# Meta values in four column tiles, and sums of the last two blocks on TensorE

**Profile.** The page is one execution under the profiler, slowest core; times in us unless marked ns, Lnnn a source line. Parts: engine busy times, 40 slices in busy tenths (PEclk is TensorE's granted clock), DMA queues, the critical chain, the costliest instruction groups (busy, mean ns, idle before and its releaser), DMA issues.

```text
span 1955.1 us, 50529 instructions; the slowest of 8 cores (1950.0 to 1955.1 us)
## 1 busy us (share of the span) xinstructions
PE 1884.9 (96%) x17960; PEld 1539.1 (79%) x17960; DVE 1329.5 (68%) x2239; ACT 1261.8 (65%) x2485; POOL 1006.9 (52%) x1144
## 2 busy tenths in 40 slices
PE   8899999998999999999999999999999999999995
PEld 7688889866777787777788979897677778777773
DVE  5875656686766666767676566568667667666776
ACT  5665455776677666778765544566667666767774
POOL 4849765843333333335583787667234333433553
PEclk9999999999999999999999999999899999999997
DMA  9423131512222222322131413132222222221112
GB/s 226 76 38 50 23 55 23 82 23 37 36 41 42 43 41 33 50 34 39 18 56 29 63 23 52 26 53 37 34 42 41 42 42 33 42 42 29 40 55 98
DMA packets 76535, 92.23 MB, mean 47 GB/s; under 512 B 41984, under 2 KB 44416, under 8 KB 74368
## 3 DMA queue, kind: packets, MB, share of 16 engines
q0 software_dynamic: 36288, 72.11, 23.5%
q1 hardware_dynamic: 40000, 16.89, 3.3%
HBM read 135.82 MB, written 8.39 MB: 74 GB/s over the span
## 4 chain that ended last, share of the span: by engine, by line
PE 89%; DVE 5%; issue 3%; ACT 2%; POOL 1%; DVEq 0%; ACTq 0%; POOLq 0%
PE ps L418 89%; DVE hnT L436 1%; DVE Y L441 1%; DVE h L441 1%; DVE SB L436 0%; DVE sz L436 0%; DVE Y L436 0%; ACT gs L430 0%; POOL SB L441 0%; DVE h L436 0%; ACT sqA L430 0%; POOL hnT L441 0%; ACT hnT L430 0%; ACT sg L430 0%; POOL SA L441 0%
## 5 line engine op out<-in xcount | busy, mean ns | idle before, releaser
L418 PE MATMUL ps<-hnT,W 128*128 128x256 bf16 (+1 forms) x9216 | 972.6, 262 | 14.0 <-DVE hnT L436 5.6
L418 PEld LDWEIGHTS ps<-hnT,W 128*128 128x128 bf16 x9216 | 823.1, 98 | 125.1 <-issue 23.8
L441 DVE TENSOR_TENSOR h<-h,ps 128x512 f32<-128x512 f32 (+2 forms) x576 | 361.5, 628 | 185.0 <-PE ps L418 173.0
L441 POOL TENSOR_TENSOR sz<-yt,rs 128x1024 bf16<-128x1024 f32 (+2 forms) x72 | 154.2, 2142 | 240.9 <-ACT rs L430 237.8
L418 PE MATMUL ps<-Y,W 128*128 128x256 bf16 (+2 forms) x2304 | 246.9, 263 | 13.4 <-DVE Y L441 11.1
L418 PE MATMUL ps<-W,hnT 128*128 128x512 bf16 x1088 | 255.6, 383 | 2.5 <-DVE sz L436 2.4
L418 PE MATMUL ps<-sz,W 128*128 128x256 bf16 (+2 forms) x2304 | 252.1, 262 | 3.5 <-DVE h L441 2.0
L418 PEld LDWEIGHTS ps<-Y,W 128*128 128x128 bf16 x2304 | 207.6, 99 | 39.7 <-issue 16.6
L418 PEld LDWEIGHTS ps<-sz,W 128*128 128x128 bf16 x2304 | 205.3, 98 | 29.3 <-issue 5.7
L441 POOL TENSOR_TENSOR o2s<-o 128x256 f32<-128x256 bf16 (+1 forms) x132 | 86.9, 658 | 245.7 <-ACT o L430 242.9
L430 ACT ACTIVATE Sb<-S,el 128x512 bf16<-128x512 f32 x256 | 177.7, 715 | 43.2 <-DVE S L436 29.6
(11 more groups left out here) (84 smaller groups left out, 2487.0 us busy)
## 6 DMA issues: line engine op xcount, KB each, us to landing
W<-wpack POOLq DMA_DIRECT2D x226, 256.0 KB, 4.8
h<-x POOLq DMA_DIRECT2D x7, 1024.0 KB, 36.9
out<-h SPq DMA_DIRECT2D x7, 1024.0 KB, 3.9
W<-wpack POOLq DMA_DIRECT2D x5, 512.0 KB, 18.5
kd<-ke SPq DMA_TRANSPOSE x144, 2.3
W<-wpack POOLq DMA_DIRECT2D x1, 1024.0 KB, 34.4
out<-h SPq DMA_DIRECT2D x2, 512.0 KB, 3.4
h<-x POOLq DMA_DIRECT2D x1, 576.0 KB, 7.1
```

What stands on the lines that cost most here:

```text
L418: ins = e.matmul(o_, lhsT=l_, rhs=r_, start=st, stop=sp_)
L441: P.op(eng, lambda e: e.tensor_tensor(out=out_, in0=a, in1=b, op=op), reads, writes, dve_dur(n) if eng == "dve" else n * 1.95 + 180.0, 60. ...
```

**Old kernel.**

| what | before |
|---|---|
| timed runs, us | 1956.59, 2295.76, 2296.57 |
| profiled execution, its own time | 1956.65 us |
| profiled execution, span of the slowest core | 1955.1 us |
| TensorE busy | 1884.9 us (96%) |
| VectorE, ScalarE, GpSimd busy | 1329.5, 1261.8, 1006.9 us |
| chain of waits that ended last | 89% on TensorE's matmuls, 5% on VectorE |
| granted TensorE clock, 1935 to 1940 us, 1940 to 1943 us, from 1943 us on | 1.00, 0.82, 0.50 |
| stores of 1024 KB and 512 KB, from issue to landing | 3.9 us, 3.4 us (median) |

**Reference program.**

```python
h = jnp.concatenate([meta (16 tokens), x (2048 tokens)], axis=1)
for i in range(4):
    h = h + mixer_i(rmsnorm(h, norm_i), ...)       # pool for i = 0, 2; GLA for i = 1, 3
return rmsnorm(h, final_norm)[:, 16:]

def rmsnorm(x, g):
    return x * rsqrt(mean(x * x, axis=-1) + EPS) * g

# GLA, 4 heads, dk = 256, dv = 512, per chunk; meta tokens are a chunk of their own
def step(S, inp):
    qb, kb, vb, lab = inp
    cum = jnp.cumsum(lab, axis=2)
    qe = qb * jnp.exp(cum)
    ke = kb * jnp.exp(-cum)
    att = where(mask, qe @ ke.T, 0.0)
    o = att @ vb + qe @ S
    g_tot = cum[:, :, -1]
    S_new = exp(g_tot) * S + (kb * exp(g_tot - cum)).T @ vb
    return S_new, o
o = o * rsqrt(mean(o * o, axis=-1) + EPS)           # per head
y = (o * head_norm) * silu(z)
return y @ w_out
```

**Modification.** The values of tile 0 are computed as four partial sums, each over a quarter of the 1024 channels, with a stationary tile of 32 token columns that goes to one of four column groups. The keys of tile 0 are copied four times side by side (`kem`, by GpSimd), so that the products over the partitions add the four partial sums; the mask for tile 0 has rows to match. In the last head of the last layer, for blocks 7 and 8, the row sums of the squared head output are taken by four matmuls with ones in place of two additions on GpSimd and one matmul. For the final norm of these two blocks TensorE multiplies the fp32 squares with fp32 ones directly, eight matmuls per block, in place of the additions and the split, which were on VectorE. Their stores are cut in two halves of four channel groups each, the first issued after four of the eight scaled writes. For block 8 the head's scaling is on VectorE in place of GpSimd. The durations that the scheduling model assumes for column-tiled matmuls change too, those of the low-rank gate projection among them.

```diff
@@ -296,6 +296,7 @@
     c = np.zeros((128, 512), np.float32)
+    c[:, 320:336] = np.tile(np.concatenate([np.triu(np.ones((16, 16), np.float32)), np.zeros((16, 16), np.float32)]), (4, 1))
     c[:, 0:128] = c[:, 128:256] = np.triu(np.ones((128, 128), np.float32))
@@ -310,6 +311,8 @@
 LZ = (1,)
+FT = NB - 2
+FB = NB - 2
 GROUPS = (1, 3, 2, 0)
@@ -348,6 +351,8 @@
     seg = sb("seg", [128, 512], BF16)
+    kem = sb("kem", [128, 2, 4, 32], BF16)
+    mtri = sb("mtri", [128, 16], BF16)
     ones = sb("ones", [128, 128], BF16)
@@ -388,7 +393,7 @@
         ("Y2", 30336, BF16, [128, 4, 256]), ("sz2", 30336, BF16, [128, 4, 256]),
-        ("U1", 32384, F32, [128, 4, 272]), ("yt", 32384, F32, [128, 4, 256]),
+        ("U1", 32384, F32, [128, 4, 272]), ("onesf", 0, F32, [128, 128]), ("sqT", 22144, F32, [128, 8, 128]), ("yt", 32384, F32, [128, 4, 256]),
         ("SA", 36736, F32, [128, 4, 272]), ("o2", 36736, BF16, [128, 4, 128]), ("o2s", 37760, F32, [128, 2, 128]),
@@ -407,10 +412,10 @@
 
-    def mm(reads, writes, lst):
+    def mm(reads, writes, lst, side=1):
         dur = 0.0
         for o_, l_, r_, st, sp_ in lst:
-            dur += max(28.0, free_n(r_) / 2.4 + 2.5)
+            dur += max(28.0, (free_n(r_) / 2.4 + 2.5) / side)
 
@@ -587,17 +593,22 @@
 
-    def norm1(bi, eng="pool", after=None):
+    def norm1(bi, eng="pool", after=None, direct=False):
         tiles, c0, n = BLOCKS[bi]
...
         qa = sqA[:, :, 0:n].rearrange("p k (a m) -> p k a m", a=2)
+        if direct and bi == NB - 1:
+            act([hb[bi]], [A["sqT"]], T["sqT"][:], hB[bi][:, :, :], AF.Square)
+            return
         op = act([hb[bi]], [b_sqA], sqA[:, :, 0:n], hB[bi][:, 0:4, :], AF.Square)
...
         act([hb[bi]], hts, hf, hB[bi][:, 4:8, :].rearrange("p k (a m) -> p k a m", a=2), AF.Square)
+        if direct:
+            return
         tt(eng, [b_sqA] + hts, hts, hf, qa, hf, ALU.add)
@@ -605,14 +616,25 @@
 
+    halves = {bi: [Buf("fin0"), Buf("fin1")] for bi in (NB - 2, NB - 1)}
+
     def norm2(li, bi):
...
         sbk = proj_bank() if statb[0] is None else statb[0]
-        mm([b_sqh, b_sql, b_ones], [bank[sbk]], [(PS[sbk][:, 0:n], ones[:], sqh[:, 0:n], True, False),
-                                                 (PS[sbk][:, 0:n], ones[:], sql[:, 0:n], False, True)])
+        if li == n_layers and bi >= FB:
+            hf = hnT[:, :, c0:c0 + n].bitcast(F32).rearrange("p (k a) m -> p k a m", a=2)
+            onesf = T["onesf"]
+            if bi == NB - 1:
+                mm([A["sqT"], A["onesf"]], [bank[sbk]], [(PS[sbk][:, 0:n], onesf[:], T["sqT"][:, k, :], k == 0, k == 7) for k in range(8)], 0.25)
+            else:
+                mm([b_sqA, A["onesf"]] + hts, [bank[sbk]], [(PS[sbk][:, 0:n], onesf[:], sqA[:, k, 0:n], k == 0, False) for k in range(4)]
+                   + [(PS[sbk][:, 0:n].rearrange("p (a m) -> p a m", a=2), onesf[:], hf[:, k], False, k == 3) for k in range(4)], 0.25)
+        else:
+            mm([b_sqh, b_sql, b_ones], [bank[sbk]], [(PS[sbk][:, 0:n], ones[:], sqh[:, 0:n], True, False),
+                                                     (PS[sbk][:, 0:n], ones[:], sql[:, 0:n], False, True)])
         r = PS[sbk][:, 0:n]
@@ -625,17 +647,21 @@
             for kc in range(8):
-                stt([hb[bi], b_rb, b_gT], [hb[bi]], hB[bi][:, kc, o0:n], hB[bi][:, kc, o0:n], gT[:, 32 + kc:33 + kc], r[:, o0:n],
+                stt([hb[bi], b_rb, b_gT], [halves[bi][kc // 4] if bi >= FT else hb[bi]], hB[bi][:, kc, o0:n], hB[bi][:, kc, o0:n], gT[:, 32 + kc:33 + kc], r[:, o0:n],
                     ALU.mult, ALU.mult)
-            dma("sp", "out%d" % (bi % 4), out[:, 8 * (a0 - NMETA):8 * (c0 + n - NMETA)].rearrange("p (k n) -> p k n", k=8),
-                hB[bi][:, :, o0:n], [hb[bi]], [], 128 * 8 * n * 4)
+                if bi >= FT and kc % 4 == 3:
+                    dma("sp", "out%d%d" % (bi, kc // 4), out[:, 8 * (a0 - NMETA):8 * (c0 + n - NMETA)].rearrange("p (k n) -> p k n", k=8)[:, kc - 3:kc + 1, :],
+                        hB[bi][:, kc - 3:kc + 1, o0:n], [halves[bi][kc // 4]], [], 128 * 4 * n * 4)
+            ov = out[:, 8 * (a0 - NMETA):8 * (c0 + n - NMETA)].rearrange("p (k n) -> p k n", k=8)
+            if bi < FT:
+                dma("sp", "out%d" % (bi % 4), ov, hB[bi][:, :, o0:n], [hb[bi]], [], 128 * 8 * n * 4)
 
...
            [(PS[b][32 * q:32 * q + 32, 0:n], Wglr[:, 2 * q + e_, :], hnT[:, 2 * q + e_, c0:c0 + n], e_ == 0, e_ == 1)
-            for e_ in range(2) for q in range(4)])
+            for e_ in range(2) for q in range(4)], 2)
         act([bank[b]], [b_glrT[bi]], glrT[:, c0:c0 + n], PS[b][:, 0:n], AF.Copy, psum=True)
@@ -650,7 +676,7 @@
             return
-        norm1(bi, "dve" if li == n_layers - 1 and bi >= NB - 2 else "pool")
+        norm1(bi, "pool", None, li == n_layers - 1 and bi >= FB)
 
@@ -897,10 +923,12 @@
                         elif n == 144:
-                            for i_, o in enumerate((0, 16)):
-                                P.dma("sp", "kd%d%d%d" % (par, dc, i_), lambda q, dc=dc, i_=i_, o=o: q.dma_start_transpose(
-                                    out=kd[:, dc, i_:i_ + 1, :], in_=ke[:, dc, o:o + 128]),
-                                    [b_ke], [b_kds[par][dc][i_]], 32768, 1000.0)
+                            if dc == 0:
+                                copy("pool", [b_ke], [b_kem], kem[:, :, :, 0:16], ke[:, :, 0:16].unsqueeze(2).to_broadcast([128, 2, 4, 16]))
+                            for i_, src in enumerate((kem[:, dc, :, :].rearrange("p a b -> p (a b)"), ke[:, dc, 16:144])):
+                                P.dma("sp", "kd%d%d%d" % (par, dc, i_), lambda q, dc=dc, i_=i_, src=src: q.dma_start_transpose(
+                                    out=kd[:, dc, i_:i_ + 1, :], in_=src),
+                                    [b_kem if i_ == 0 else b_ke], [b_kds[par][dc][i_]], 32768, 1000.0)
 
@@ -910,8 +938,13 @@
                 vn = "vb%d" % (t_ % 3)
-                mm(rd + Wb[s][1], [bank[b]],
-                   [(PS[b][:, :], hnT[:, kc, c0 + o:c0 + o + 128], Wv[:, kc, :], kc == 0, kc == 7) for kc in range(8)])
+                if t_ == 0:
+                    mm(rd + Wb[s][1], [bank[b]],
+                       [(PS[b][32 * q:32 * q + 32, :], hnT[:, 2 * q + e_, 0:32], Wv[:, 2 * q + e_, :], e_ == 0, e_ == 1)
+                        for e_ in range(2) for q in range(4)], 4)
+                else:
+                    mm(rd + Wb[s][1], [bank[b]],
+                       [(PS[b][:, :], hnT[:, kc, c0 + o:c0 + o + 128], Wv[:, kc, :], kc == 0, kc == 7) for kc in range(8)])
                 act([bank[b]], [A[vn]], T[vn][:, :], PS[b][:, :], AF.Copy, psum=True)
@@ -940,13 +973,15 @@
             todo = [x for x in offs_of(bi) if not (last and x[0] == 0)]
-            mm([A["ke%d" % par], A["qe%d" % par]], [bank[3]],
-               [(PS[3][:, o:o + m], ke[:, dc, o:o + 128], qe[:, dc, o:o + m], dc == 0, dc == 1) for t_, o, m in todo for dc in range(2)])
+            lhs = lambda t_, o, dc: kem[:, dc, :, :].rearrange("p a b -> p (a b)") if t_ == 0 else ke[:, dc, o:o + 128]
+            mm([A["ke%d" % par], A["qe%d" % par]] + ([b_kem] if bi == 0 else []), [bank[3]],
+               [(PS[3][:, o:o + m], lhs(t_, o, dc), qe[:, dc, o:o + m], dc == 0, dc == 1) for t_, o, m in todo for dc in range(2)])
             if n == 256:
...
                 for t_, o, m in todo:
-                    tt("dve", [bank[3], b_tri], [b_am], am[:, o:o + m], PS[3][:, o:o + m], tri[:, 0:m], ALU.mult)
+                    mk, b_mk = (mtri, b_mtri) if t_ == 0 else (tri, b_tri)
+                    tt("dve", [bank[3], b_mk], [b_am], am[:, o:o + m], PS[3][:, o:o + m], mk[:, 0:m], ALU.mult)
 
@@ -970,8 +1005,14 @@
                 tt("dve", [bank[5], b_sz], [A["yt"]], yt[:, :, o:o + m], po, sz[:, :, o:o + m], ALU.mult)
-                tt("pool", [A["o2"]], [A["o2s"]], o2s[:, :, 0:m], o2[:, 0:2, 0:m], o2[:, 2:4, 0:m], ALU.add)
-                tt("pool", [A["o2s"]], [A["os"]], os[:, o:o + m], o2s[:, 0, 0:m], o2s[:, 1, 0:m], ALU.add)
+                if not (last and hd == 3 and bi >= FT):
+                    tt("pool", [A["o2"]], [A["o2s"]], o2s[:, :, 0:m], o2[:, 0:2, 0:m], o2[:, 2:4, 0:m], ALU.add)
+                    tt("pool", [A["o2s"]], [A["os"]], os[:, o:o + m], o2s[:, 0, 0:m], o2s[:, 1, 0:m], ALU.add)
+
+        def rowsum(k_, k):
+            hd, bi = steps[k_]
+            t_, o, m = offs_of(bi)[k]
+            mm([A["o2"], b_ones], [bank[3]], [(PS[3][:, o:o + m], ones[:], T["o2"][:, ec, 0:m], ec == 0, ec == 3) for ec in range(4)])
 
@@ -983,12 +1024,11 @@
             vb = T[vn]
-            kp = 16 if t_ == 0 else 128
             for dc in range(2):
...
                 sn = "Sb%d%d" % (t_ % 2, dc)
-                mm([b_kds[par][dc][k], A[vn]], [bank[b]], [(PS[b][:, :], kd[0:kp, dc, k, :], vb[0:kp, :], True, True)])
+                mm([b_kds[par][dc][k], A[vn]], [bank[b]], [(PS[b][:, :], kd[:, dc, k, :], vb[:, :], True, True)])
                 if t_ == 0:
```

(16 more changed lines are left out.)

**Forecast.** The prediction took TensorE to bound the kernel and a chain over VectorE to bound the tail. It summed 1956.6 - 9 (meta values) - 2 (squares) - 0.4 (last store) = 1945 us, between 1937 and 1955.

**After the run.** The edit saved 0.65% of the run time.

The changed kernel takes 1943.5 us (median of three undisturbed timed runs, 1943.2 to 1945.9; a fourth took 1942.7) against 1956.5 us before; the ratio is 0.9935, with a 95% interval from 0.9911 to 0.9959. (Some executions of either kernel are disturbed, as the times of 2050 and 2296 us show, in which cores of a die run at a lower clock; they are left out on both sides.) The gain is 13 us, 0.65%, by the slowest core of each execution. The median core of the profiled executions gained 17 us, from 1954.4 to 1937.4 us.

The account below looks back on a forecast made before the run.

Parts of the forecast that it names:

- its sum for the end: Tail: 2 us from additions moved off VectorE plus about 0.4 us for the smaller last store.
- 10 us from their own time, 9 counted: Gated layers' meta tile: 1.27 us saved eight times, 10 us, counted as 9 because block 0 may shift other waits.
- Multiplying by eight: Gated layers: the value tile's 1.27 us saving taken once per head and layer, so eight times, 10 us.
- the stretch that was read: Tail rows cited: squares' additions of 1.22, 0.69 and 0.42 us, TensorE's 4.24 us wait, scaled writes starting at 1944.6.
- the 3.4 us that the prediction worked out from it for block 7: Final norm: with four passes for fp32, block 7's sums alone take 3.4 us at full clock, tail gain near 1.5 us.
- the bf16 price in its sum: Final norm: sixteen fp32 matmuls would cost 1.5 us at the bf16 pitch, and VectorE would gain up to 4 us.
- a halving that no row supported: Final norm: half of VectorE's possible gain of up to 4 us was counted, 2 us.
- The chief fear: Block 0: reordered streams open new waits; tail: fp32 matmuls run at clock 0.5; ends slower, 1962 us; no separate chance given.
- fall within 2%: Whole kernel: a time within 2% of before had chance 0.97, faster by over 2% 0.01, slower by over 2% 0.02.

Follow-up runs that it names:

- the transposes reordered: Changed kernel with the transposes of the copied meta keys issued ahead of the two of block 0's other keys: 1944.0 us, ratio 0.9938 to the kernel before.

**Why the total was right and its parts were not.**

The cause of the measured gain of 13 us is two changes of about equal worth: the meta tile's values computed by four column groups at once, and an end in which TensorE takes sums that it used to wait for and the final writes and stores go in halves. With everything in the last two blocks put back, the kernel took 1950.0 us, so that the column tiles are worth 6.5 us by themselves; what the end's changes add to them is the other 6.5 us. Taken away in the other order, the two are worth 4.1 and 8.8 us; each of these differences is uncertain by about 3 us, and the whole gain by nearly 5, so the split is near one half each and no finer by the times alone. The traces' stretches are finer: 7.8 us in the two gated layers and 6.3 us behind the last value matmuls.

The step of the prediction that failed is its sum for the end. It took the end to be bound by one chain, VectorE's additions of the squares, counted 2 us for these and 0.4 us for a smaller last store, and put everything else at nothing. The end gave 6.3 us. TensorE's wait for the head's row sums (1.6 us) and the waits among the scaled writes (1.2 us) were missing, the store was counted at half its worth, and 1.8 us came with the low clock and the order of the work, which the sum did not have.

**The meta values: 10 us from their own time, 9 counted, 7.8 measured.** The step was to read the price of four column groups from the low-rank gate projection, 0.44 us for eight matmuls of 256 columns, and to expect 0.45 us plus drain for eight of 512. They took 0.66 us with the drain, against 1.89 us for the full tile, which is 1.23 us eight times. That four groups work at once is shown: with all eight matmuls sent to one group the 64 of them were busy for 16.5 us in place of 5.3 us and the kernel took 1950.9 us, 7.4 us more. The Trainium skill, TensorEngine Tiling (Array Packing), section When to Use Tiling, calls a stationary tile of 32 columns four-fold column tiling; 16.5 to 5.3 is 3.1-fold, with the drain of each group in both.

Multiplying by eight, once for each of the four heads of two layers, was nearly right in the sum but not place by place. Of the four heads in the middle of a layer, three became 1.3 us shorter (136.3 to 135.0 us in the second layer, and 136.3 again with the full tile put back) and one 0.7 us. The first head of the first layer gained nothing: 178.3 us before, 178.7 after, and 176.1 with the full tile put back. The first head of the second layer gained 1.9 us, and its last head nothing (144.0 to 144.8 us). The last head of the first layer gained 2.6 us, of which 1.5 are the four groups: it took 145.0 us with all matmuls in one group. In the first layer's first head a new wait of 2.9 us for the transposed copy of the meta keys stood out, but taking it away changed nothing (1944.0 us), since waits for the values' copy and for the gate's product took its place, and with one column group the head took 176.4 us although the keys were copied all the same. What bounds that head was not settled.

**The end: 2.4 us forecast, 6.3 us measured.** The traces and the runs show four terms:

- The row sums of the head's output were left out of the sum. Before the change TensorE waited 3.02 us for GpSimd's additions, a row of the timeline 11 us ahead of the squares, outside the stretch that was read. With these sums alone put back, the last stretch grew by 1.6 us and the kernel took 1946.1 us.
- The fp32 squares were counted at 2 us. With the additions put back the stretch grew by 1.1 us, and its part from the first square to the first scaled write by 1.4. TensorE's wait of 4.2 us for VectorE went, but the fp32 matmuls are no small matter: block 7's eight take from 1928.72 to 1932.25, 3.53 us or 0.44 us each, and block 8's 1.95 us in a row behind them. Bf16 matmuls of 256 columns start 0.11 us apart, so fp32 costs four times as much. The Trainium skill, FP8 and Floating Point Precision, section TensorE Precision Notes, gives four passes for true fp32; this trace agrees, and the 3.4 us that the prediction worked out from it for block 7 was nearer than the bf16 price in its sum. Between the two kernels this part went from 8.8 to 6.95 us. So 2 us was not far off, but by a halving that no row supported.
- The halved stores were counted at 0.4 us for the smaller transfer. The last store takes 2.7 us from issue to landing at 256 KB and took 3.5 us at 512 KB, and the time from the last write to the end fell by 0.8 us in the median of the cores. Not foreseen was that the halves are also two separate chains of dependence. The program makes a scaled write wait for the one before it into the same tile; with the halves of a block tracked as two, it puts the writes of the two in turns, and none waits for its neighbour. The 16 writes took 6.44 us before, and 5.29 us with the change. They took 5.28 and 5.29 us with the squares or the row sums put back, which kept the halves, and 6.44 us again with the whole end put back. So this part is worth 0.8 + 1.2 = 2.0 us by the traces. It was not run alone, and block 8's scaling on VectorE neither.
- These three make 4.7 us, and the end put back as a whole cost 4.5 us. The other 1.8 us came although the old end was in place: it took 33.4 us beside the column tiles and 35.2 us before. TensorE's granted clock is part of it: before, it was 0.50 from 1925 to 1930 us and 0.83 in the next 5 us, behind 5 us in which TensorE had been busy for only 2.0. With the old end put back, the stretch took 33.4 us on the five cores on which the clock came back sooner and 35.0 us on the three on which it did not. The order of TensorE's work had moved too, and one core of the kernel before needed 34.7 us with the clock back as soon, so the two are not told apart, and why the clock came back sooner was not shown.

The chief fear, that the fp32 matmuls would run at the low clock of the tail, did not come true: the clock was 1.00 from 1928 to 1934 us, with TensorE busy for 5.9 of the 6 us.

```profile
1928.00:1931.00 3.00, 2.89 (x19) 2.52 (x20) 2.72 (x7) 1.63 (x2) 0.00 (x0) 1.00 0.02 5
1931.00:1934.00 3.00, 3.00 (x23) 2.85 (x21) 0.96 (x3) 0.82 (x2) 0.00 (x0) 1.00 0.55 229
```

These are windows of the changed kernel's slowest core: busy time of TensorE, its weight loads, VectorE, ScalarE and GpSimd, then the granted clock and the DMA. Before, the same place had TensorE idle and a clock of 0.82, then 0.50. With the additions put back on VectorE, TensorE was busy there for 0.95 of 5 us, and the clock of these 5 us was 0.59. So the work moved onto TensorE also kept its clock up.

**The total.** The forecast of 1945 us met 1943.5 us, but partly because its errors offset each other. The end gave 3.9 us more than was counted, the layers 1.2 us less, and the rest is luck: the median core gained 17 us and the slowest only 13, since the cores drifted apart, 1950.0 to 1955.1 us before and 1934.2 to 1942.0 us after. That a real change of 0.65% would fall within 2% was right; that it is faster at all is clear from the interval.

**What to carry to other kernels.**

Multiply a saving by the number of places only after looking at each kind of place: here the middle heads of a layer gave what the matmuls cost or nearly so, while its first and last heads gave anything from nothing to twice that. Read a tail from the last big matmul group to the end as one chain, and list every wait in it, also those before the stretch that the change seems to be about. Splitting an output in two for its store can also split the chain of waits among the writes to it, if the program tracks the halves apart; here that was worth more than the smaller transfer.

**What the runs showed of the hardware.**

- Eight matmuls with 32-column stationary tiles and 512 columns are busy for 0.66 us over four column groups and 2.06 us in one; with the full 128-column tile it is 1.89 us. A narrow tile in one group is not cheaper than a full one.
- A half-clock stretch in the middle of the end costs up to about 2 us: with the transposes reordered, the end took 30.4 to 30.6 us on the two cores that ran about 6 us at 0.50 there, and 28.4 to 28.5 us on the six that did not.
- fp32 matmuls of 128x128 by 256 columns took 0.44 us each and by 128 columns 0.24 us (1.95 us for eight, drain included), at full clock.
- VectorE's scaled writes of 128x256 started 0.59 us apart before the change where each waited for the one before, and 0.39 us apart with two halves to alternate between; 128x128 ones 0.45 and 0.26 us. In the middle of the old stretch, where the writes of blocks 7 and 8 took turns, a pair took 0.65 us, which is 0.39 + 0.26. The chain of waits shows the starts, before the change and after:

```profile
1944.60 0.49 DVE h L436
...
1945.18 0.49 DVE h L436
...
1950.24 0.36 DVE h L436
...
1950.69 0.35 DVE h L436
```

```profile
1934.31 0.14 DVE h L441
...
1934.70 0.14 DVE h L441
...
1937.43 0.14 DVE h L441
...
1937.69 0.14 DVE h L441
```
